# A mixture-of-experts opening in another order: four down tiles ahead of the small expert's first tiles

## The chip, the cores and the metric

The kernel runs on one core of one Trainium2 chip. The metric is the device time of one execution in microseconds; the time of a kernel is the median of its runs.

## What is computed

Two layers of a decoder trunk over 256 tokens of 1024 columns, in float32. The part that the change touches is the end of the second layer, a top-2-of-8 mixture of experts:

```python
def swiglu(x, w_gate, w_up, w_down):
    return (jax.nn.silu(x @ w_gate) * (x @ w_up)) @ w_down

def moe_swiglu(x, w_router, w_gate, w_up, w_down):
    logits = (x @ w_router).astype(jnp.float32)
    top_vals, top_idx = lax.top_k(logits, TOP_K)
    top_w = jax.nn.softmax(top_vals, axis=-1)
    gates = jnp.sum(jax.nn.one_hot(top_idx, N_EXPERTS, dtype=jnp.float32) * top_w[..., None], axis=-2)
    out = jnp.zeros_like(x)
    for e in range(N_EXPERTS):
        out = out + gates[..., e:e + 1].astype(x.dtype) * swiglu(x, w_gate[e], w_up[e], w_down[e])
    return out
```

Each expert has a gate and an up matrix of 1024 x 3584 and a down matrix of 3584 x 1024.

## The kernel before

The experts are taken in pairs ("duos"): a **wide** one, for up to 128 gathered tokens, and a **small** one, for up to 64. Expert 0 is always the first wide one. Which expert is the first small one is known only when the router's counts have been ranked; VectorE then writes the names into `job_int` and raises `ids_ready`. The 3584 hidden columns are cut into four blocks of 896. A block of a duo is a step of 24 weight tiles: 4 gate and 4 up tiles of the wide expert, its 4 down tiles, and the same 12 of the small expert, whose down tiles run one step later.

A tile takes this way. SyncE loads it into one of six slots `raw` (`load`, L402), as soon as the low part of the tile six before it is made (`lo_made`). ScalarE copies it to `w_hi` (four slots, L704) as its high part, when the product of the tile four before it is done (`tile_used`). VectorE makes the low part `w_lo` = `raw` - `w_hi` (three slots, L2021), when the product three tiles before is done. TensorE multiplies: a wide up or gate tile in three passes (`wide_up`, L1798), one of the small expert in two (`small_up`, L1819: its rows stand twice in `x_two`, as high and as low halves), a wide down tile in three (`wide_down`, L1835), a small down tile in two (`small_down`, L1871). An up or gate tile is 128 x 1792 floats (896 KB), a down tile 128 x 2048 (1024 KB), a block's fourth down tile half of that. The tiles go through all engines in one fixed order, by number, so a tile's place in the order sets when each engine meets it.

Tiles are numbered within a step (`tile_at`); the opening has numbers 4 to 23. Before the change these are: 4 to 7 the gate tiles of expert 0, 8 to 11 its up tiles, 12 to 15 the gate tiles of the first small expert, then alternating 16, 18, 20, 22 the down tiles of expert 0 and 17, 19, 21, 23 the up tiles of the small expert. Tile 24 is the first of the next step. Numbers in the text below are these.

Between the products stand, for the wide expert: `silu_wide` on ScalarE (`e_silu_made`), `hidden_wide` on VectorE (L2480), `turn_wide` on TensorE (7 transposes, L1772, `hidT_ready`), `turned_wide` on ScalarE (`hidT_hi`, L1075) and `low_wide` on VectorE (`hidT_lo`, L2485); the down product needs both. For the small expert: `gather_small` on TensorE (L1732, into a bank of PSUM), then `gathered_small` on ScalarE (L1045) and on VectorE (L2453), which write `x_two`. `clear_wide` zeroes the two banks that hold the wide expert's sums. `count_pairs` and `share_routes` on VectorE belong to the routing. The order around the change on SyncE is these lines:

```python
sp.wait_ge(ids_ready, 1)
first_small = sp.value_load(job_int[0:1, MOST:MOST + 1], min_val=0, max_val=EXPERTS - 1)
for k in range(4):
    up(eg, first_small, 0, k, 12 + k, None, None)
second_half(0, first_small, 0, None, None)
```

Of the kernel before, what the change touches and what calls it, by code (L numbers as in the profile page):

```python
# [113 lines left out]
def trunk(nc, x, p, rel_bias, final_norm, e_norm_mix, e_w_in, e_conv_w, e_sinks, e_w_out,  # L114
# [11 lines left out]
    with ExitStack() as ctx:  # L126
# [214 lines left out]
        def size_of(i, opening=False, final=False):  # L341


            if i >= STEP_TILES:
                return TILE if final and i != STEP_TILES + 3 else TILE // 2 if final else UP
            if final and i >= 16:
                return UP if i < 20 else TILE if i < 23 else TILE // 2
            if i >= 16:
                return UP if i % 2 else TILE if i < 22 else TILE // 2
            return UP if opening else {5: TILE, 7: TILE, 12: TILE, 14: TILE // 2}.get(i, UP)  # L350
# [44 lines left out]
        def _(sp):  # L395
# [108 lines left out]
            for k in range(4):  # L504
                if k == 2:
                    for t in range(TT):
                        sp.wait_ge(rows_scaled, t + 1)
                        sp.dma_start(xn_dram[t * P:(t + 1) * P, :], xn[:, t]).then_inc(xn_stored, 16)
                up(eu, 0, 0, k, 8 + k, None, None)
            sp.wait_ge(ids_ready, 1)  # L510
            first_small = sp.value_load(job_int[0:1, MOST:MOST + 1], min_val=0, max_val=EXPERTS - 1)
            for k in range(4):
                up(eg, first_small, 0, k, 12 + k, None, None)
            second_half(0, first_small, 0, None, None)
# [177 lines left out]
        def _(act):  # L692
# [348 lines left out]
            def gathered_small(j=None):  # L1041

                act.wait_ge(gather_ready, 3 if j is None else 3 * j + 3)
                for k in range(KC):
                    ins = act.activation(x_two[:, k, 0:SMALL], bank[6][:, k * SMALL:(k + 1) * SMALL], ACT.Copy,  # L1045
                                         scale=gainT[:, k, 4:5])
                ins.then_inc(xg_hi_made, 1)
# [147 lines left out]
            def opening():  # L1195
# [4 lines left out]
                st(8, None, None)  # L1200
                gathered_small()
                st(9, None, None)
                for i in range(10, 14):
                    st(i, None, None)
                turned_wide(None, None)
                st(14, None, None)
                second_half(None, None)
# [37 lines left out]
        def _(pe):  # L1245
# [481 lines left out]
            def gather_small():  # L1727

                pe.wait_ge(pick_made, 2 * TT)
                for c in range(KC):  # L1730
                    for t in range(TT):
                        mm = pe.matmul(bank[6][:, c * SMALL:(c + 1) * SMALL], xn[:, t, c * P:(c + 1) * P],  # L1732
                                       pick_s[:, t], start=t == 0, stop=t == TT - 1)
# [235 lines left out]
            for k in range(4):  # L1969
                wide_up(2, k, 8 + k, None, None)  # L1970
                if k == 0:
                    gather_small()
# [3 lines left out]
            clear_wide()  # L1976
            small_up(0, 0, 12, None, None)
            small_up(0, 1, 13, None, None)
            turn_wide(None, None)
            small_up(0, 2, 14, None, None)  # L1980
            small_up(0, 3, 15, None, None)
            last = last_duo(pe)

            with pe.Fori(0, last) as j:
                with pe.Fori(1, BLOCKS) as b:
                    second_half(j, b + (-1))
                    first_half(b, j)
                second_half(j, BLOCKS - 1, turn_next=True)
                first_half(BLOCKS, j, first=True)
            for b in range(1, BLOCKS):  # L1990
                second_half(last, b - 1, placing=b == 2)
                first_half(b, last)
            final_half(last, BLOCKS - 1)
# [12 lines left out]
        def _(ve):  # L2006
# [442 lines left out]
            def gathered_small(j=None):  # L2449

                ve.wait_ge(xg_hi_made, 3 if j is None else 3 * j + 3)
                for k in range(KC):
                    ins = ve.scalar_tensor_tensor(out=x_two[:, k, SMALL:P], in0=bank[6][:, k * SMALL:(k + 1) * SMALL],  # L2453
# [127 lines left out]
            gathered_small()  # L2581
# [3 lines left out]
            lo(11)  # L2585
            lo(12)
            lo(13)
            low_wide(None, None)
# [51 lines left out]
```

## Time and profile before

| | us |
|---|---|
| three runs of the kernel before | 1379.65, 1381.65, 1383.87 |
| median | 1381.65 |
| span of the profiled execution | 1383.7 |
| PE busy | 1331.8 (96%) |
| DVE busy | 1147.2 (83%) |
| ACT busy | 990.3 (72%) |
| DMA moved | 447.36 MB, mean 323 GB/s over the span |

PE is TensorE, DVE VectorE, ACT ScalarE, POOL GpSimd, SP SyncE. The profile gives one execution with its span from the first to the last instruction; its device time is not listed apart from the three runs. Busy shares are means over stages with different limits: the first third of the span is the first layer and the attention, the rest is the expert stage, about 460 to 1345 us. Matmul ends are modelled, so a busy PE is not PE at its peak. Times are microseconds from the span's start.

### The profile page before, as it was taken

To read this page: it belongs to the slowest core of one execution; us is meant where nothing else is said; L and a number is where in the kernel's file an instruction comes from. 1 tells how busy PE (TensorE), PEld (TensorE's weight loads), DVE (VectorE), ACT (ScalarE), POOL (GpSimd) and SP (SyncE) were. 2 spreads that over 40 slices of the span, in tenths; PEclk is the share of its full clock that TensorE was granted. 3 is DMA by queue.
4 is the path that set the end of the run, shared out by engine and by line. 5 is a ranking of instruction groups with operands and counts; after the bars stand their busy time and mean duration, and the time that the engine had idled before them with its cause. 6 is when DMAs were issued, how large, how long until landed. Compare 5 with 4: busy or idle time off the path is not lost.

```text
span 1383.7 us, 19518 instructions
## 1 busy us (share of the span) xinstructions
PE 1331.8 (96%) x6863; PEld 1145.6 (83%) x6863; DVE 1147.2 (83%) x1052; ACT 990.3 (72%) x959; POOL 132.9 (10%) x119
## 2 busy tenths in 40 slices
PE   9999999999999999999999999999999999999987
PEld 8988888888997888878879888878888887787865
DVE  5776545467665899999999999999999999899986
ACT  5545444446455787888878878887888888787884
POOL 2000000000000088910010000000000002000000
PEclk9999999999999999999999999999999999999999
DMA  9655656567542799999999999999999999999980
GB/s 323 240 159 194 189 194 195 183 211 220 185 141 98 264 403 411 408 408 411 397 403 413 409 411 412 402 411 401 407 412 410 400 413 407 411 408 401 373 362 31
DMA packets 135590, 447.36 MB, mean 323 GB/s; under 512 B 8409, under 2 KB 30053, under 8 KB 123246
## 3 DMA queue, kind: packets, MB, share of 16 engines
q1 hardware_dynamic: 130560, 430.99, 81.3%
q0 software_dynamic: 3072, 8.91, 1.9%
q10 hardware_dynamic: 1902, 6.71, 1.4%
q8 instruction: 34, 0.56, 0.2%
q14 instruction: 22, 0.18, 0.0%
HBM read 438.04 MB, written 8.54 MB: 323 GB/s over the span
## 4 chain that ended last, share of the span: by engine, by line
PE 54%; DMA 18%; DVE 15%; issue 8%; ACT 4%; SPq 1%; ACTq 0%; DVEq 0%
PE banks L1249 16%; PE banks L1798 14%; DVE w_lo L2021 11%; DMA raw<-in_o_exp_gate 9%; PE banks L1283 6%; DMA raw<-in_o_exp_down 5%; PE banks L1557 4%; PE banks L1871 4%; PE banks L1819 4%; ACT w_hi L704 3%; DMA raw<-in_o_exp_up 2%; DMA raw<-in_e_w_in 1%; PE banks L1782 1%; SPq L402 1%; PE banks L1835 1%
## 5 line engine op out<-in xcount | busy, mean ns | idle before, releaser
L2021 DVE TENSOR_TENSOR w_lo<-raw,w_hi 128x1792 fp32r<-128x1792 f32 (+1 forms) x454 | 919.2, 2064 | 119.4 <-PE banks L1249 49.8
L704 ACT ACTIVATE w_hi<-raw 128x1792 fp32r<-128x1792 f32 (+1 forms) x454 | 784.6, 1737 | 270.9 <-PE banks L1249 79.7
L1819 PE MATMUL banks<-w_lo,x_hi 128*128 128x448 f32 x512 | 131.0, 378 | 16.3 <-DVE w_lo L2021 15.8
L1798 PE MATMUL banks<-w_hi,x_hi 128*128 128x448 f32 x512 | 128.0, 372 | 0.0
L1819 PEld LDWEIGHTS banks<-w_lo,x_hi 128*128 128x128 f32 x512 | 91.4, 188 | 42.0 <-DVE w_lo L2021 35.9
L1819 PE MATMUL banks<-w_hi,x_hi 128*128 128x448 f32 x512 | 125.7, 368 | 0.3 <-ACT w_hi L704 0.2
L1798 PE MATMUL banks<-w_lo,x_hi 128*128 128x448 f32 x512 | 125.7, 367 | 0.1
L1798 PE MATMUL banks<-w_hi,x_lo 128*128 128x448 f32 x512 | 125.3, 366 | 0.0
L1249 PE MATMUL banks<-w_hi,x_lo 128*128 128x512 f32 (+1 forms) x304 | 108.6, 357 | 0.3 <-DVE x_lo L2056 0.3
L1819 PEld LDWEIGHTS banks<-w_hi,x_hi 128*128 128x128 f32 x512 | 96.4, 189 | 14.3 <-ACT w_hi L704 1.4
L1249 PE MATMUL banks<-w_hi,x_hi 128*128 128x512 f32 (+1 forms) x304 | 108.1, 356 | 0.0
L1249 PE MATMUL banks<-w_lo,x_hi 128*128 128x512 f32 (+1 forms) x304 | 108.1, 356 | 0.0
L1798 PEld LDWEIGHTS banks<-w_lo,x_hi 128*128 128x128 f32 x512 | 95.9, 188 | 9.5 <-DVE w_lo L2021 1.1
L1798 PEld LDWEIGHTS banks<-w_hi,x_lo 128*128 128x128 f32 x512 | 96.2, 188 | 8.2
L1798 PEld LDWEIGHTS banks<-w_hi,x_hi 128*128 128x128 f32 x512 | 93.7, 188 | 8.7
L1835 PE MATMUL banks<-w_lo,m_hi 128*128 128x512 f32 x224 | 64.1, 400 | 1.6 <-DVE w_lo L2021 1.3
L1871 PE MATMUL banks<-w_hi,m_hi 128*128 128x512 f32 x224 | 64.2, 402 | 0.8 <-DVE m_hi L2508 0.8
L1249 PEld LDWEIGHTS banks<-w_hi,x_lo 128*128 128x128 f32 x304 | 57.5, 189 | 8.9 <-DVE x_lo L2056 0.7
L1249 PEld LDWEIGHTS banks<-w_lo,x_hi 128*128 128x128 f32 x304 | 57.5, 189 | 8.1
L1249 PEld LDWEIGHTS banks<-w_hi,x_hi 128*128 128x128 f32 x304 | 57.5, 189 | 8.1
L1835 PE MATMUL banks<-w_hi,m_hi 128*128 128x512 f32 x224 | 63.3, 398 | 0.9 <-ACT m_hi L1075 0.9
L1835 PE MATMUL banks<-w_hi,m_lo 128*128 128x512 f32 x224 | 63.1, 395 | 0.1
(343 smaller groups left out, 1863.6 us busy)
## 6 DMA issues: line engine op xcount, KB each, us to landing
raw<-in_o_exp_gate SPq DMA_DIRECT2D x128, 896.0 KB, 8.0
raw<-in_o_exp_up SPq DMA_DIRECT2D x128, 896.0 KB, 9.1
raw<-in_o_exp_down SPq DMA_DIRECT2D x96, 1024.0 KB, 8.5
raw<-in_o_exp_down SPq DMA_DIRECT2D x32, 512.0 KB, 7.7
raw<-in_o_w_qkv SPq DMA_DIRECT2D x12, 1024.0 KB, 5.8
raw<-in_e_ffn_gate SPq DMA_DIRECT2D x11, 1024.0 KB, 5.3
raw<-in_e_ffn_up SPq DMA_DIRECT2D x11, 1024.0 KB, 5.2
raw<-in_e_ffn_down SPq DMA_DIRECT2D x11, 1024.0 KB, 5.0
```

The lines of the kernel that those rows point to most:

```text
L402: sp.dma_start(raw[:, slot, 0:src.shape[1] * src.shape[2]].rearrange("p (c n) -> p c n", c=src.shape[1]), src)\
L704: act.activation(w_hi[:, at % HI, 0:size], raw[:, at % RAW, 0:size], ACT.Copy).then_inc(hi_made, 1)
L1249: mm = pe.matmul(dst, stat_hl[a], mov_hl[b], start=start and i == 0, stop=stop and i == 2)
L1283: mm = pe.matmul(dst, both(w, ALL, k, slice(f * P, (f + 1) * P))[s], both(XHL, ALL, k)[m], start=start and (k, i) == (0, 0), stop=(k, i) = ...
L1557: mm = pe.matmul(bank[4 + b][:, :], (ffn_hi, ffn_lo)[s][parity][:, c + kk, t * P:(t + 1) * P], w[m][:, kk, half * HALF:(half + 1) * HALF], ...
L1782: mm = pe.transpose(turned[:, q * P:(q + 1) * P], src[:, chunk_of(q)], ident)
L1798: mm = pe.matmul(bank[first + f][:, 0:CUT // 2], x[:, 2 * k + kk, 0:P], w[:, kk, f * (CUT // 2):(f + 1) * (CUT // 2)], start=start and kk ...
L1819: mm = pe.matmul(bank[first + f][:, 0:CUT // 2], x_two[:, 2 * k + kk, :], w[:, kk, f * (CUT // 2):(f + 1) * (CUT // 2)], start=start and k ...
L1835: mm = pe.matmul(bank[6 + half], (hidT_hi, hidT_lo)[s][:, 2 * k + kk, :], w[m][:, kk, half * HALF:(half + 1) * HALF], start=False, stop=en ...
L1871: mm = pe.matmul(bank[4 + half], hid_two[:, 2 * k + kk, :], w[m][:, kk, half * HALF:(half + 1) * HALF], start=False, stop=end, skip_group_ ...
L2021: ve.tensor_tensor(w_lo[:, at % LO, 0:size], raw[:, at % RAW, 0:size], w_hi[:, at % HI, 0:size], ALU.subtract)\
```

## The change

The opening's order becomes: 4 to 11 as before, **12 to 15 the four down tiles of expert 0**, 16 to 19 the gate tiles and 20 to 23 the up tiles of the first small expert. The wait for `ids_ready` stands ahead of tile 16 instead of tile 12. `gather_small` runs behind the last up tile of expert 0 instead of behind the first, into another bank (4 instead of 6), and behind `clear_wide`. TensorE's loops are cut between steps at another place: the opening now contains the whole second half, so a loop body is `first_half`, `second_half` of one block instead of the second half of one block and the first of the next. ScalarE and VectorE change their own order to match.

```diff
--- before.py
+++ after.py
@@ -341,13 +341,15 @@
         def size_of(i, opening=False, final=False):
 
 
+            if opening:
+                return {12: TILE, 13: TILE, 14: TILE, 15: TILE // 2}.get(i, UP)
             if i >= STEP_TILES:
                 return TILE if final and i != STEP_TILES + 3 else TILE // 2 if final else UP
             if final and i >= 16:
                 return UP if i < 20 else TILE if i < 23 else TILE // 2
             if i >= 16:
                 return UP if i % 2 else TILE if i < 22 else TILE // 2
-            return UP if opening else {5: TILE, 7: TILE, 12: TILE, 14: TILE // 2}.get(i, UP)
+            return {5: TILE, 7: TILE, 12: TILE, 14: TILE // 2}.get(i, UP)
 
         def chunk_of(q):
 
@@ -507,11 +509,14 @@
                         sp.wait_ge(rows_scaled, t + 1)
                         sp.dma_start(xn_dram[t * P:(t + 1) * P, :], xn[:, t]).then_inc(xn_stored, 16)
                 up(eu, 0, 0, k, 8 + k, None, None)
+            for k in range(4):
+                down(0, 0, k, 12 + k, None, None)
             sp.wait_ge(ids_ready, 1)
             first_small = sp.value_load(job_int[0:1, MOST:MOST + 1], min_val=0, max_val=EXPERTS - 1)
             for k in range(4):
-                up(eg, first_small, 0, k, 12 + k, None, None)
-            second_half(0, first_small, 0, None, None)
+                up(eg, first_small, 0, k, 16 + k, None, None)
+            for k in range(4):
+                up(eu, first_small, 0, k, 20 + k, None, None)
             last = last_duo(sp)
             with sp.Fori(0, last) as j:
                 wide, small = wide_of(j), small_of(j)
@@ -1041,8 +1046,9 @@
             def gathered_small(j=None):
 
                 act.wait_ge(gather_ready, 3 if j is None else 3 * j + 3)
+                src = bank[4 if j is None else 6]
                 for k in range(KC):
-                    ins = act.activation(x_two[:, k, 0:SMALL], bank[6][:, k * SMALL:(k + 1) * SMALL], ACT.Copy,
+                    ins = act.activation(x_two[:, k, 0:SMALL], src[:, k * SMALL:(k + 1) * SMALL], ACT.Copy,
                                          scale=gainT[:, k, 4:5])
                 ins.then_inc(xg_hi_made, 1)
 
@@ -1197,14 +1203,21 @@
                 for i in range(4, 8):
                     st(i, None, None)
                 silu_wide(None, None)
-                st(8, None, None)
-                gathered_small()
-                st(9, None, None)
-                for i in range(10, 14):
+                for i in range(8, 12):
                     st(i, None, None)
                 turned_wide(None, None)
-                st(14, None, None)
-                second_half(None, None)
+                gathered_small()
+                for i in range(12, 19):
+                    st(i, None, None)
+                used(19, None, None)
+                gate_copy()
+                split_at(19 + HI, None, None)
+                st(20, None, None)
+                st(21, None, None)
+                used(23, None, None)
+                up_copy()
+                split_at(22 + HI, None, None)
+                split_at(23 + HI, None, None)
 
             gathered(0)
             projected(0)
@@ -1729,7 +1742,7 @@
                 pe.wait_ge(pick_made, 2 * TT)
                 for c in range(KC):
                     for t in range(TT):
-                        mm = pe.matmul(bank[6][:, c * SMALL:(c + 1) * SMALL], xn[:, t, c * P:(c + 1) * P],
+                        mm = pe.matmul(bank[4][:, c * SMALL:(c + 1) * SMALL], xn[:, t, c * P:(c + 1) * P],
                                        pick_s[:, t], start=t == 0, stop=t == TT - 1)
                 mm.then_inc(gather_ready, 1)
 
@@ -1968,28 +1981,32 @@
             pe.wait_ge(proj_made, 4)
             for k in range(4):
                 wide_up(2, k, 8 + k, None, None)
-                if k == 0:
-                    gather_small()
+            clear_wide()
+            gather_small()
+            turn_wide(None, None)
+            for k in range(4):
+                wide_down(k, 12 + k, None, None)
             pe.wait_ge(e_silu_made, 1)
             pe.wait_ge(xg_hi_made, 3)
             pe.wait_ge(xg_lo_made, 3)
-            clear_wide()
-            small_up(0, 0, 12, None, None)
-            small_up(0, 1, 13, None, None)
-            turn_wide(None, None)
-            small_up(0, 2, 14, None, None)
-            small_up(0, 3, 15, None, None)
+            for k in range(4):
+                small_up(0, k, 16 + k, None, None)
+            for k in range(4):
+                small_up(2, k, 20 + k, None, None)
             last = last_duo(pe)
 
             with pe.Fori(0, last) as j:
-                with pe.Fori(1, BLOCKS) as b:
-                    second_half(j, b + (-1))
+                with pe.Fori(1, BLOCKS - 1) as b:
                     first_half(b, j)
+                    second_half(j, b)
+                first_half(BLOCKS - 1, j)
                 second_half(j, BLOCKS - 1, turn_next=True)
                 first_half(BLOCKS, j, first=True)
-            for b in range(1, BLOCKS):
-                second_half(last, b - 1, placing=b == 2)
+                second_half(j, BLOCKS)
+            for b in range(1, BLOCKS - 1):
                 first_half(b, last)
+                second_half(last, b, placing=b == 1)
+            first_half(BLOCKS - 1, last)
             final_half(last, BLOCKS - 1)
             small_down(0, 0, last, BLOCKS)
             small_down(1, 1, last, BLOCKS)
@@ -2449,8 +2466,9 @@
             def gathered_small(j=None):
 
                 ve.wait_ge(xg_hi_made, 3 if j is None else 3 * j + 3)
+                src = bank[4 if j is None else 6]
                 for k in range(KC):
-                    ins = ve.scalar_tensor_tensor(out=x_two[:, k, SMALL:P], in0=bank[6][:, k * SMALL:(k + 1) * SMALL],
+                    ins = ve.scalar_tensor_tensor(out=x_two[:, k, SMALL:P], in0=src[:, k * SMALL:(k + 1) * SMALL],
                                                   scalar=gainT[:, k, 4:5], in1=x_two[:, k, 0:SMALL], op0=ALU.mult, op1=ALU.subtract)
                 ins.then_inc(xg_lo_made, 1)
 
@@ -2578,14 +2596,14 @@
             lo(7)
             count_pairs()
             lo(8)
-            gathered_small()
             lo(9)
             lo(10)
             hidden_wide(None, None)
             lo(11)
+            low_wide(None, None)
+            gathered_small()
             lo(12)
             lo(13)
-            low_wide(None, None)
             lo(14)
             share_routes()
             for i in range(15, 20):
```

On SyncE, the queue that issues the loads, between the up tiles of expert 0 and the loop over the duos. Before:

```order
L402 DMA raw<-in_o_exp_up 128x2x896 [waits lo_made] x2
L511 TENSOR_LOAD job_int [waits ids_ready]
L511 ISA x2
L402 ISA [waits lo_made]
L402 DMA raw<-in_o_exp_gate 128x2x896
...
L402 DMA raw<-in_o_exp_down 128x2048 [waits lo_made]
L402 DMA raw<-in_o_exp_up 128x2x896 [waits lo_made]
...
L402 DMA raw<-in_o_exp_down 128x1024 [waits lo_made]
L402 DMA raw<-in_o_exp_up 128x2x896 [waits lo_made]
L332 TENSOR_LOAD job_int [waits count_ready]
```

and now:

```order
L404 DMA raw<-in_o_exp_up 128x2x896 [waits lo_made] x2
L404 DMA raw<-in_o_exp_down 128x2048 [waits lo_made] x3
L404 DMA raw<-in_o_exp_down 128x1024 [waits lo_made]
L515 TENSOR_LOAD job_int [waits ids_ready]
L515 ISA x2
L404 ISA [waits lo_made]
L404 DMA raw<-in_o_exp_gate 128x2x896
...
L404 DMA raw<-in_o_exp_up 128x2x896 [waits lo_made] x4
L332 TENSOR_LOAD job_int [waits count_ready]
```

The four down loads now stand ahead of the wait for the experts' names, and the small expert's eight loads behind it.

On VectorE, from the count of pairs to the low parts of the next step (w_lo is a tile's low part; L2453 is the small rows, L2480 the hidden rows, L2485 their turned low half). Before:

```order
L2421 TENSOR_SCALAR job_int<-work 1x1 [waits vec_step]
L2021 TENSOR_TENSOR w_lo<-raw,w_hi 128x1792 [waits hi_made,tile_used]
L2453 SCALAR_TENSOR_TENSOR x_hi<-banks,gainT,x_hi 128x64 [waits xg_hi_made]
...
L2021 TENSOR_TENSOR w_lo<-raw,w_hi 128x1792 [waits hi_made,tile_used] x2
L2480 TENSOR_TENSOR work<-work,banks 128x896 [waits e_silu_made,tile_used]
...
L2021 TENSOR_TENSOR w_lo<-raw,w_hi 128x2048 [waits hi_made,tile_used]
L2485 TENSOR_TENSOR m_lo<-banks,m_hi 128x896 [waits hidT_hi_made]
```

and now:

```order
L2438 TENSOR_SCALAR job_int<-work 1x1 [waits vec_step]
L2038 TENSOR_TENSOR w_lo<-raw,w_hi 128x1792 [waits hi_made,tile_used]
L2038 TENSOR_TENSOR w_lo<-raw,w_hi 128x2048 [waits hi_made,tile_used] x2
L2498 TENSOR_TENSOR work<-work,banks 128x896 [waits e_silu_made,tile_used]
L2038 TENSOR_TENSOR w_lo<-raw,w_hi 128x2048 [waits hi_made,tile_used]
L2503 TENSOR_TENSOR m_lo<-banks,m_hi 128x896 [waits hidT_hi_made]
L2471 SCALAR_TENSOR_TENSOR x_hi<-banks,gainT,x_hi 128x64 [waits xg_hi_made]
...
L2038 TENSOR_TENSOR w_lo<-raw,w_hi 128x1024 [waits hi_made,tile_used]
```

The small rows moved from ahead of tile 12's low part to ahead of tile 15's, behind the turned hidden rows.

On TensorE, behind the last up product of expert 0 (L1862, now L1875, is the clearing; L1772, now L1785, turns the hidden rows; L1745 gathers the small rows). Before:

```order
L1862 MATMUL banks<-x_hi,zeros_r 128x512 [waits xg_lo_made,xg_hi_made,e_silu_made]
...
L1819 MATMUL banks<-w_hi,x_hi 128x448 [waits hi_made]
...
L1819 MATMUL banks<-w_lo,x_hi 128x448 [waits lo_made]
...
L1772 MATMUL banks<-cst,work 128x128 [waits e_hid_made]
...
L332 TENSOR_LOAD job_int [waits count_ready]
```

and now:

```order
L1875 MATMUL banks<-x_hi,zeros_r 128x512 x2
L1745 MATMUL banks<-work,xn 128x64 [waits pick_made]
...
L1785 MATMUL banks<-cst,work 128x128 [waits e_hid_made]
...
L1848 MATMUL banks<-w_hi,m_hi 128x512 [waits hi_made,hidT_hi_made]
...
L1848 MATMUL banks<-w_hi,m_lo 128x512 [waits hidT_lo_made]
...
L1832 MATMUL banks<-w_hi,x_hi 128x448 [waits xg_lo_made,hi_made,xg_hi_made,e_silu_made]
```

The turned hidden rows are followed at once by the down products that need them; the small expert's products, which stood around the turn, come behind.

## Rows read from the trace of the kernel before

**Rows 1.** The page, 40 equal slices of the span: DMA busy tenths and rate.
```profile
DMA  9655656567542799999999999999999999999980
GB/s 323 240 159 194 189 194 195 183 211 220 185 141 98 264 403 411 408 408 411 397 403 413 409 411 412 402 411 401 407 412 410 400 413 407 411 408 401 373 362 31
```

**Rows 2.** Windows: busy time of each engine in one step of the expert stage.
```profile
core 0: us, PE busy (x) PEld busy (x) DVE busy (x) ACT busy (x) POOL busy (x), PEclk, DMA share, GB/s
511.00:565.00 54.00, 52.26 (x250) 44.52 (x249) 51.26 (x31) 44.70 (x33) 46.47 (x46) 1.00 1.02 411
```

**Rows 3.** Waits of SyncE's queue: who waited for whom, total, times, longest.
```profile
SPq L511 <- DVE job_int L2411: 8.0, 1, 8.0
```

**Rows 4.** Timeline of SyncE: start, length, what is issued.
```profile
448.52 7.20 SPq L402 DMA_DIRECT2D raw<-in_o_exp_up  x2
464.68 2.30 SPq L402 DMA_DIRECT2D raw<-in_o_exp_gate  x4
...
476.49 0.35 SPq L402 DMA_DIRECT2D raw<-in_o_exp_down  x1
...
488.43 0.37 SPq L402 DMA_DIRECT2D raw<-in_o_exp_up  x1
```

**Rows 5.** Windows of the opening; the last two columns are DMA share and GB/s.
```profile
460.00:465.00 5.00, 5.00 (x29) 4.28 (x28) 4.86 (x13) 3.49 (x3) 0.00 (x0) 1.00 0.00 0
465.00:469.00 4.00, 4.00 (x33) 3.92 (x33) 3.86 (x8) 0.00 (x0) 0.00 (x0) 1.00 0.77 249
469.00:480.00 11.00, 10.94 (x53) 9.22 (x52) 8.80 (x13) 8.34 (x12) 0.00 (x0) 1.00 1.03 414
...
495.00:499.00 4.00, 4.00 (x20) 3.48 (x19) 3.84 (x5) 2.90 (x2) 3.84 (x3) 1.00 0.98 342
```

**Rows 6.** Timeline of VectorE: start, length of the group, line, count; idle before in brackets.
```profile
453.03 4.49 DVE L2021 TENSOR_TENSOR w_lo<-raw,w_hi 128x2048 fp32r<-128x2048 f32 x2
...
458.47 2.03 DVE L2021 TENSOR_TENSOR w_lo<-raw,w_hi 128x1792 fp32r<-128x1792 f32 x1
...
461.21 2.02 DVE L2021 TENSOR_TENSOR w_lo<-raw,w_hi 128x1792 fp32r<-128x1792 f32 x1
...
463.94 3.94 DVE L2021 TENSOR_TENSOR w_lo<-raw,w_hi 128x1792 fp32r<-128x1792 f32 x2
...
468.68 2.03 DVE L2021 TENSOR_TENSOR w_lo<-raw,w_hi 128x1792 fp32r<-128x1792 f32 x1
472.90 1.62 DVE L2453 SCALAR_TENSOR_TENSOR x_hi<-banks,gainT,x_hi 128x64 fp32r<-128x64 f32 x8 [2.20 <-ACT x_hi L1045]
...
478.31 1.08 DVE L2480 TENSOR_TENSOR work<-work,banks 128x896 f32<-128x896 f32 x1
...
488.31 0.36 DVE L2427 TENSOR_SCALAR work<-work 128x8 f32<-128x8 f32 x2
488.58 9.50 DVE L2021 TENSOR_TENSOR w_lo<-raw,w_hi 128x2048 fp32r<-128x2048 f32 x5
```

**Rows 7.** Timeline of ScalarE, the small rows and the turned hidden rows.
```profile
471.14 1.73 ACT L1045 ACTIVATE x_hi<-banks,gainT 128x64 fp32r<-128x64 f32 x8
...
484.17 0.89 ACT L1075 ACTIVATE m_hi<-banks 128x896 fp32r<-128x896 f32 x1
```

**Rows 8.** Timeline of TensorE: gather, turn, two passes of a down product.
```profile
464.20 3.68 PE L1732 MATMUL banks<-work,xn 128*128 128x64 f32 x32
...
479.45 1.10 PE L1772 MATMUL banks<-cst,work 128*128 128x128 f32 x7
...
490.09 1.09 PE L1835 MATMUL banks<-w_hi,m_hi 128*128 128x512 f32 x4
491.02 1.07 PE L1835 MATMUL banks<-w_hi,m_lo 128*128 128x512 f32 x4
```

**Rows 9.** Chain that ended last: start, length, what; loads count from issue to landing.
```profile
464.68 4.77 DMA raw<-in_o_exp_gate
...
498.11 8.99 DMA raw<-in_o_exp_up
...
572.62 2.44 PE banks L1798 x12
```

## The prediction

> **What bounds the kernel now.** I read the page's 40 slices first. From slice 14 on, the DMA engines are busy in nine tenths or more of each slice, at about 400 GB/s, and slices 11 and 12 before it fall to 141 and 98 GB/s [rows 1]. So the expert stage streams weights, and a hole in the stream stands right at its opening. The windows come next: in a step of the stage (24 tiles, some 54 us) the DMA share is 1.02 at 411 GB/s, while VectorE is busy 51.3 of 54 us and TensorE 52.3 [rows 2]. The three are close, but the stream is the one that never pauses; VectorE leaves a little room in each step. Time won in the hole is therefore kept to the end only if the queue is then never empty, and time lost by the engines in the opening is paid only once the queue has run dry.
>
> Now the hole. SyncE issues up tiles 10 and 11 at 448.52 and about 455.3 and then waits 8.0 us for the experts' names [rows 3, 4]. That wait ends at 463.7, and the four small gate tiles 12 to 15 go from 464.68 on [rows 4]. Nothing moves between 460 and 465; the four microseconds after that carry 249 GB/s, and from 469 on 414 [rows 5]. 249 GB/s over 4 us is 996 KB, which takes 2.4 us at 412 GB/s: the full stream effectively starts at 466.6, that is 1.9 us behind the issue of tile 12. I use these two numbers, 412 GB/s and 1.9 us, below. An up or gate tile (917,504 bytes) then takes 2.23 us, a down tile (1,048,576) 2.55, the fourth down tile, half as large, 1.27.
>
> **The change part by part.** The tiles, their bytes and the products are the same in number; nothing is added or removed. What moves is the order, and the name wait goes from ahead of tile 12 to ahead of tile 16.
>
> *The name wait.* A load into the ring of six needs the low part of the tile six before it. VectorE ends those of tiles 6 to 11 at 457.52, 460.5, 463.23, 465.9, 467.9 and 470.7 [rows 6]. So without the name wait tile 12 can go at 457.55, 13 at 460.55, 14 at 463.3, and 15 only at 465.95, 1 us before it went anyway (the issues of 12 to 15 fill 464.68 to 466.98). The 8.0 us are worth 7.1 us for one tile, 4 for the next, 2 for the third. Tile 16, now dynamic, has its name since 463.7 and waits for its slot alone, as before.
>
> *What follows in the ring.* I carry the new order through with the durations of before.
> TensorE ends tile 8 at 464.20. It now goes straight on with 9 to 11 (2.44 us each [rows 9], with 0.15 us for a low part) to 471.7, clears, and gathers the small rows afterwards, 3.68 us [rows 8], to 475.6. VectorE no longer stops 2.20 us for the small rows ahead of tile 12 [rows 6]: its low parts of 12 and 13 (2.2 us each) end at 472.85 and 475.05, and it makes the hidden rows (1.08) by 476.1. TensorE turns them (1.10 [rows 8]), ScalarE copies them (0.89 [rows 7]) by 478.2, and VectorE, which has meanwhile done tile 14 (478.25), makes their low half by 479.3. ScalarE's small-row copies (1.73 [rows 7]) end at 479.8, VectorE's (1.62) at 481.4. The down products start at 478.2 with 0.93 per pass [rows 8] and end tiles 12 to 15 at 481.1, 483.9, 486.7 and 488.1. A low part needs the product three tiles back, so VectorE ends 15 at 482.6, 16 at 486.0, 17 at 488.75 and 18, behind the 0.36 us of routing [rows 6], at 491.0. Its waits here are 0.6, 1.4 and 0.8 us: what was 2.20 us of idle becomes 2.8.
> The issues of tiles 18 to 24 come out at 472.9, 475.1, 478.3, 482.65, 486.1, 488.85 and 491.05; before, tile 18 went at 476.49, tile 23 at 488.43 [rows 4]. The lead of 3.6 us at tile 18 is gone at tile 23.
>
> *The stream.* Start is the later of issue plus 1.9 and the end of the tile ahead. Ends: tile 12 462.0, 13 465.0, 14 467.75, 15 469.1, 16 472.0, 17 474.9, 18 477.1, 19 479.3, 20 482.4, 21 486.8, 22 490.2, 23 493.0. From tile 24 on the queue is never empty. The gaps between them add up to 6.9 us. Before, the gap was one of 7.15 us (459.45 to 466.6) and tile 23 ended at 466.6 + 11.01 MB / 412 GB/s = 493.3. **The hole is mostly cut in pieces, not closed**: 0.3 us of lead.
>
> *Two corrections, both on the gain's side.* The stretch 495 to 499 moves 342 GB/s [rows 5], 0.7 us of lost bytes while the queue was deep; the new stream is shallower there and I take this as regained. Tile 28, issued at 498.11, landed 8.99 us later, at 507.10 [rows 9]; the new stream ends its data at 504.1 and lands it at about 504.8, 2.3 us sooner. This second reading also counts queueing, so it is the upper end. Between 0.3 and 2.3 I take 1.0, the lead and the lost bytes, since only these are bytes.
>
> *The compute side.* VectorE did tiles 18 to 22 in 9.50 us from 488.58, ending at 498.08 [rows 6]; the new order has five equal tiles (1.94 each) and ends at 498.75. That is 0.7 us late, and TensorE now reads its loop count just ahead of the next block, where before this stood beside a wait; I put 1 us on it (on SyncE the step from the names, 463.7, to the issue at 464.68 is of that size). Both are paid only if the queue runs dry: tile 28 had 8.99 us from issue to landing where tile 12, behind an empty queue, had 4.77 [rows 9], so 4.2 us of queue covers them, and VectorE's 2.7 spare microseconds per step [rows 2] recover them. I cost them at nothing. ScalarE's copy of the small expert's gate sums now waits for tile 19 (about 494.6) instead of 15; behind it stands the high part of tile 23, made by 497.2 and wanted at 499.6, so this is free too. The tail behind the last load, the POOL routing (0.4 us later, needed a block and more later) and the bank of the gather cost nothing either. The loops on TensorE are cut at another place, with the same products.
>
> **Sum.** The profiled execution has a span of 1383.7 us, 2.05 above the median of the three runs, 1381.65; what lies around the span is not shown, so I move the median: 1381.65 - 1.0 = 1380.6. Bounds: 7.15 us if no gap stays (1374.5), and 0.7 to 1.7 us lost if the engines' lateness is paid in full (1383.4).
>
> **The rivals.** *The hole closes.* If the low parts of tiles 15 to 17 do not wait as I reckon, the stream runs on from 459.45: 1374.5. For it speaks that the name wait does go; against it that SyncE's next wait, for the ring, stood behind it all along [rows 4, 6]. Chance 0.08.
> *The queue drains faster than 412.* The lead is 493.3 against 493.0, and both ends depend on the rate: the old stream has 10.09 MB more than the new one's last tile to move from 466.6, the new one is tied to the issue at 488.85. At 418 GB/s both end together, above that the change loses; the 414 of [rows 5] leaves 0.2 us. This gives 1381.7, no change, if the loss at 495 to 499 also recurs. Chance 0.22. The Trainium skill, page "DMA: Bandwidth & Descriptors", section "Where 436 GB/s comes from", puts the ceiling at 435 GB/s and so speaks against the change: by it (an estimate) tile 23 would end at 491.9 before and 492.9 now, 1.0 us later, 1382.7. The trace does not bear that out: the deep queue moved 411 to 414 [rows 2, 5].
> *The down products come late.* Everything that used to lie beside products of the small expert (turn 1.10, copy 0.89, low half 1.09, small rows 1.73 and 1.62) now stands between the up products and the first free slot. If all 6.4 us is exposed instead of 2.8 us, VectorE is 4.3 us late at tile 23. From 4.2 us on the queue is empty, and every further microsecond is lost: with TensorE's 1 us that is 1.1 lost, 1382.8; to be slower by 0.3% it would take 8.3 us. For it: TensorE had just one such wait (about 1 us) before and has little idle time. Chance 0.10 that it decides at all.
>
> **How the numbers follow.** A measurement can tell about 0.3%, 4.1 us, from no change. The forecast, 1380.6, has 0.60; the three rivals have 0.08, 0.22 and 0.10. Within 0.3% lie the forecast, the faster drain and most of the late products. Faster than 1377.5 is the closed hole and a little of the forecast: 0.10. Slower than 1385.8 is the tail of the late products: 0.04. Same: 0.86. The runs of before spread over 1379.65 to 1383.87, so a median moves by a microsecond by itself; the range is 1377.0 to 1383.6.
>
> **What would show it.** Right: tile 12 is issued near 457.6, the DMA row between 460 and 465 is no longer 0, and gaps in the stream stand instead between 482 and 491, with VectorE waiting for TensorE there; the last load lands about 1 us sooner. Wrong: no gap behind 470 (the hole is closed), or a DMA share below 1.00 in the windows after 500 (the engines set the pace), or a TensorE wait of over 3 us ahead of the first down product.

## The result and the profile after

The changed kernel takes **1408.98 us** (median of five runs, 1408.39 to 1411.55), the kernel before 1382.03 in the runs beside it: a ratio of 1.0194 [1.0179, 1.0208], 27 us **slower**. The forecast was 1380.6, in a range of 1377.0 to 1383.6. The profiled execution has a span of 1406.7.

The page's slices, which answer to [rows 1], show first where the time is not lost. Each slice is 35 us:

```profile
PEclk9999999999999999999989999998999999999999
DMA  9655555567542999999997999997999999999980
GB/s 323 231 171 191 193 181 194 193 214 231 176 133 87 330 392 410 411 409 400 410 388 295 409 411 411 397 410 285 395 412 409 403 405 403 412 408 405 403 355 31
```

From slice 14 on the stream is as full as before, with two exceptions: 295 and 285 GB/s, around 750 and 965 us; TensorE's clock dips in the second of them and just ahead of the first. Both lie far behind the edited opening.

**The opening.** SyncE issues tile 12 at 457.43 and goes on as below; the rows are start, length, what and how many (compare [rows 4]):

```profile
457.43 8.75 SPq L404 DMA_DIRECT2D raw<-in_o_exp_down  x4
467.96 7.58 SPq L404 DMA_DIRECT2D raw<-in_o_exp_gate  x4
478.22 11.07 SPq L404 DMA_DIRECT2D raw<-in_o_exp_up  x4
491.78 5.87 SPq L404 DMA_DIRECT2D raw<-in_o_exp_gate  x4
499.07 0.37 SPq L404 DMA_DIRECT2D raw<-in_o_exp_up  x1
```

VectorE waits where it was reckoned to wait (its timeline; compare [rows 6]): 0.54 for the gathered rows, then 1.50 and 0.69 for TensorE.

```profile
479.77 1.62 DVE L2471 SCALAR_TENSOR_TENSOR x_hi<-banks,gainT,x_hi 128x64 fp32r<-128x64 f32 x8 [0.54 <-ACT x_hi L1051]
481.43 1.23 DVE L2038 TENSOR_TENSOR w_lo<-raw,w_hi 128x1024 fp32r<-128x1024 f32 x1
484.15 2.03 DVE L2038 TENSOR_TENSOR w_lo<-raw,w_hi 128x1792 fp32r<-128x1792 f32 x1 [1.50 <-PE banks L1848]
486.87 2.02 DVE L2038 TENSOR_TENSOR w_lo<-raw,w_hi 128x1792 fp32r<-128x1792 f32 x1 [0.69 <-PE banks L1848]
...
489.08 9.97 DVE L2038 TENSOR_TENSOR w_lo<-raw,w_hi 128x1792 fp32r<-128x1792 f32 x5
```

The windows of the opening (columns as in [rows 2]; the last two are DMA share and GB/s; compare [rows 5]) show the hole gone from 460 to 469 and the stream thin from 469 to 499:

```profile
460.00:465.00 5.00, 5.00 (x25) 4.32 (x24) 4.86 (x13) 4.10 (x4) 0.00 (x0) 1.00 1.00 385
465.00:469.00 4.00, 4.00 (x20) 3.36 (x19) 3.86 (x8) 3.13 (x2) 0.00 (x0) 1.00 0.89 362
469.00:480.00 11.00, 9.77 (x63) 8.56 (x62) 10.46 (x8) 5.53 (x11) 0.00 (x0) 1.00 0.97 325
480.00:485.00 5.00, 5.00 (x24) 4.12 (x23) 3.47 (x10) 2.56 (x2) 0.00 (x0) 1.00 0.81 246
485.00:490.00 5.00, 5.00 (x25) 4.32 (x24) 4.31 (x5) 3.99 (x3) 0.68 (x1) 1.00 0.90 312
490.00:495.00 5.00, 5.00 (x27) 4.63 (x26) 5.00 (x3) 5.00 (x5) 4.84 (x3) 1.00 0.96 316
495.00:499.00 4.00, 3.97 (x19) 2.98 (x17) 4.00 (x3) 3.91 (x3) 3.84 (x3) 1.00 0.97 327
...
460.00:507.00 47.00, 44.06 (x223) 37.52 (x221) 43.80 (x49) 33.65 (x30) 17.19 (x11) 1.00 0.95 340
```

Before, the whole stretch reads:

```profile
460.00:507.00 47.00, 45.97 (x232) 38.96 (x231) 44.33 (x49) 34.85 (x31) 17.77 (x6) 1.00 0.89 349
```

349 less 340 GB/s over 47 us is 0.42 MB, 1.0 us at 412 GB/s, behind. So the opening lost about a microsecond where one was to be won. That is not the 27.

**Where they are.** TensorE's timeline at two places, one in each thin slice (start, length, instruction; idle time before it in brackets):

```profile
730.31 0.73 PE L1811 MATMUL banks<-w_hi,x_hi 128*128 128x448 f32 x1 [4.21 <-ACT w_hi L709]
735.55 1.28 PE L1811 MATMUL banks<-w_hi,x_hi 128*128 128x448 f32 x3 [4.51 <-issue]
...
962.15 0.74 PE L1811 MATMUL banks<-w_hi,x_hi 128*128 128x448 f32 x1 [4.24 <-ACT w_hi L709]
967.12 1.28 PE L1811 MATMUL banks<-w_hi,x_hi 128*128 128x448 f32 x3 [4.23 <-issue]
```

TensorE stands still for 4.2 us, does one matmul, and stands still for 4.2 to 4.5 us again. Of the second pause the profile says "issue": TensorE waits for nothing that is recorded. These are the two places where its loop over the duos (`with pe.Fori(0, last) as j`) jumps back to its start. The chain that ended last runs through the pause:

```profile
731.04 4.51 issue
735.55 3.72 PE banks L1811 x11
```

What it does to the rest, in windows of 2 us:

```profile
730.00:732.00 2.00, 0.73 (x1) 0.50 (x2) 0.69 (x1) 0.22 (x1) 0.00 (x0) 0.50 1.02 409
732.00:734.00 2.00, 0.00 (x0) 0.00 (x0) 0.00 (x0) 0.00 (x0) 0.00 (x0) 0.50 1.04 416
734.00:736.00 2.00, 0.45 (x2) 0.41 (x2) 0.00 (x0) 0.00 (x0) 0.00 (x0) 0.50 0.98 397
736.00:738.00 2.00, 2.00 (x7) 1.78 (x6) 0.00 (x0) 0.00 (x0) 0.00 (x0) 0.50 0.46 177
738.00:740.00 2.00, 2.00 (x13) 1.87 (x13) 0.00 (x0) 0.00 (x0) 0.00 (x0) 0.88 0.00 0
740.00:742.00 2.00, 2.00 (x12) 1.85 (x12) 1.29 (x2) 1.87 (x2) 0.00 (x0) 1.00 0.00 0
...
744.00:746.00 2.00, 2.00 (x11) 1.82 (x10) 1.97 (x3) 2.00 (x2) 0.00 (x0) 1.00 0.76 176
```

The stream runs on until about 737 from what was issued. Then VectorE and ScalarE have nothing, no slot of the ring comes free, and from 737 to 744 nothing moves. TensorE, which did one matmul between 726 and 735, comes back at a granted clock of 0.50, its lower level of 1.2 GHz, and has 2.4 GHz back between 738 and 740. A step without a jump, and the steps behind each of the two jumps, against [rows 2]:

```profile
511.00:565.00 54.00, 53.17 (x260) 46.85 (x259) 52.37 (x32) 46.42 (x34) 46.41 (x45) 1.00 1.02 409
...
728.00:782.00 54.00, 47.18 (x223) 41.68 (x224) 42.49 (x26) 38.25 (x28) 0.00 (x0) 0.91 0.84 322
...
964.00:1018.00 54.00, 50.88 (x241) 44.76 (x241) 44.08 (x27) 37.92 (x28) 0.00 (x0) 0.94 0.84 322
```

The first is as before. In each of the others, 411 less 322 GB/s over 54 us is 4.8 MB, 11.7 us at 412 GB/s; twice that is 23 of the 27 us.

**What TensorE waits for.** The page's list of DMA queues has one of kind "instruction", q8, whose packets changed. That it carries TensorE's code is seen in experiment 5 below, which edits TensorE's program alone and moves this row again. After, and then before:

```profile
q8 instruction: 54, 0.88, 0.3%
```

```profile
q8 instruction: 34, 0.56, 0.2%
```

0.88 MB / 54 is 16 KB a packet. Up to the loop, one packet is fetched for every 257 instructions that the trace counts (a matmul is two, weight load and product; register and semaphore instructions count too). Counted so, with each loop taken once, TensorE's program has about 8,890 instructions before and 9,410 after: some 35 and 37 packets. So about 18 of after's 54 are fetched a second or third time. In the window 700 to 1140 us, all inside the loop, before has no packet at all; after has

```profile
q8 instruction: 17, 0.28, 0.3%
```

The loop body before is 1,104 instructions, with the inner loop counted once; after it is 1,630, since `first_half(BLOCKS - 1, j)` and the last two `second_half` are written out behind the inner loop. The reading so far: it no longer stays whole in TensorE's instruction store, and each jump back waits for code.

### The profile page after: what moved, and what is told of

Read it like the earlier page. It is cut to its first block, busy times and chain, and to the rows that moved or that the text cites. A ratio compares the mean times of both kernels' runs of the same rounds, so it can differ in the third digit from the quotient of the medians.

```text
span 1406.7 us, 19490 instructions
## 1 busy us (share of the span) xinstructions
PE 1336.0 (95%) x6863; PEld 1149.4 (82%) x6863; DVE 1147.4 (82%) x1052; ACT 990.2 (70%) x959; POOL 133.8 (10%) x119
## 4 chain that ended last, share of the span: by engine, by line
PE 55%; DMA 16%; DVE 15%; issue 8%; ACT 5%; SPq 1%; ACTq 0%; DVEq 0%
PE banks L1262 15%; PE banks L1811 15%; DVE w_lo L2038 11%; DMA raw<-in_o_exp_gate 8%; DMA raw<-in_o_exp_down 7%; PE banks L1296 5%; PE banks L1570 4%; PE banks L1832 4%; PE banks L1884 3%; ACT w_hi L709 3%; PE banks L1848 2%; DMA raw<-in_e_w_in 1%; PE banks L1795 1%; SPq L404 1%; DVE work L2509 1%
## 5 line engine op out<-in xcount | busy, mean ns | idle before, releaser
L709 ACT ACTIVATE w_hi<-raw 128x1792 fp32r<-128x1792 f32 (+1 forms) x454 | 784.2, 1737 | 264.6 <-PE banks L1262 79.7
```

The source lines that it names most:

```text
L709: act.activation(w_hi[:, at % HI, 0:size], raw[:, at % RAW, 0:size], ACT.Copy).then_inc(hi_made, 1)
```

## The experiments

All kernels keep the tiles and products of the one they are made from, apart from the narrow matmuls added in 5 to 11. "Pause" is a TensorE wait without a recorded cause at a jump back.

**1. After's opening, before's loop.** The rest of duo 0 is written out on TensorE, and the loop over the duos runs from 1 with before's body:

```diff
-            with pe.Fori(0, last) as j:
-                with pe.Fori(1, BLOCKS - 1) as b:
-                    first_half(b, j)
-                    second_half(j, b)
...
+            with pe.Fori(1, last) as j:
+                with pe.Fori(1, BLOCKS) as b:
+                    second_half(j, b + (-1))
+                    first_half(b, j)
+                second_half(j, BLOCKS - 1, turn_next=True)
+                first_half(BLOCKS, j, first=True)
```

> The changed kernel with its new opening, but TensorE's outer loop cut back to the old length: the first duo is written out ahead of it, and the loop body is again two steps (1104 instructions instead of 1630). Theory A (the long loop body does not stay in TensorE's instruction store, so each of the two jumps back waits for code): the loss goes, 1380 to 1382 us, no instruction loads between about 720 and 1100 us beyond those of straight code. Rival R1 (the new opening itself costs the time): 1409 us, as the changed kernel. Rival R2 (the jump costs because it lands ahead of a first half, where the engine has no slack): 1381 us too; it is told apart by the next run.

1384.87 us, ratio 1.0014 [1.0004, 1.0025], no pause: some 3 us above the expected range, but 24 of the 27 us are gone. The opening is not the loss; the loop is.

**2. Before's opening, a long loop.** The last inner step is written out, 1,633 instructions:

```diff
-                with pe.Fori(1, BLOCKS) as b:
+                with pe.Fori(1, BLOCKS - 1) as b:
                     second_half(j, b + (-1))
                     first_half(b, j)
+                second_half(j, BLOCKS - 2)
+                first_half(BLOCKS - 1, j)
```

> The kernel before, its opening untouched, with one step of the inner loop written out, so that the outer loop body has 1633 instructions and still jumps back to a second half. Theory A: 1404 to 1408 us, two TensorE pauses of about 9 us at the jumps, instruction loads all through the loop. R1 (opening): 1382 us, no change. R2 (where the jump lands): 1382 us, no change.

1382.54 us, ratio 0.9997 [0.9988, 1.0006], no pause, no packet fetched in the loop between 700 and 1140. As long a loop as after's costs nothing here: length alone is not the cause.

**3. After with duo 0 written out ahead of its long loop**, which then jumps back once (`with pe.Fori(1, last) as j:` around after's body):

> The changed kernel with the first duo written out and the long loop body (1631 instructions) kept for the rest, so the outer loop jumps back once instead of twice. Theory A: half of the loss stays, 1394 to 1397 us, one pause of about 9 us. R1 (opening): 1409 us. R2 (where the jump lands): 1395 us.

1383.31 us, ratio 1.0014 [1.0000, 1.0029], no pause: missed. The same body with the same place to land was free.

**4. Before with its inner loop unrolled**, 2,156 instructions:

```diff
-                with pe.Fori(1, BLOCKS) as b:
-                    second_half(j, b + (-1))
+                for b in range(1, BLOCKS):
+                    second_half(j, b - 1)
```

> The kernel before with the inner loop written out whole: 2156 instructions per turn of the outer loop, two jumps back. If the price is one per jump back (theory A), it is as the long loop above, 1404 to 1408 us. If every step that is not in the store pays when it is fetched (A2, straight code costs too), it is above that by a third, 1412 us or more. R1: 1382 us.

1391.64 us, ratio 1.0063 [1.0047, 1.0078], packets fetched all through the loop, and one pause for each jump (waits of TensorE: total, times, longest):

```profile
PE banks L1835 <- issue: 10.7, 2, 5.4
```

So such a pause is not tied to after's code, but it cost a third of what was expected.

What 1 to 4 leave: the pause depends on length and on something that differs between 2, 3 and after. The place of the loop in the 16 KB packets does. A loop of 1,630 instructions touches seven packets or eight, according to where it begins. The next seven kernels move the code of after, before or experiment 2 and change nothing else, by narrow matmuls in the warm-up at the start of the program (N = 60 here):

```diff
                 pe.matmul(bank[1][:, 0:P], zeros_r[:, :], zeros_r[:, :], start=True, stop=True)
+            for i in range(N):
+                pe.matmul(bank[1][0:8, 0:8], zeros_r[:, 0:8], zeros_r[:, 0:8], start=True, stop=True)
```

**5. After, moved by 120 instructions.**

> After, with 60 narrow matmuls (120 instructions) more in TensorE's warm-up at the start of the program; the loop, its length and everything in the expert stage as in after, only each instruction of TensorE lies 120 instructions later in the code. Theory P (the code comes in packets of 256 instructions, some seven of them stay at hand with the one being fetched, and a jump back is free only if every packet that the loop touches is still there): after's loop of 1630 instructions touches eight packets as it lies now (packets 21 to 28, as far as the trace lets them be counted) and seven when moved by 120; so no pause at the two jumps, no packets fetched in the loop between its first and last turn, 41 packets or so on the instruction queue in place of 54, and 1383 to 1389 us (the opening's own worth plus up to 3 us of the added warm-up). Rival L (it is the loop's length, or where the jump lands, at the start of a tile's first half): two pauses of about 9 us and 1409 to 1413 us as before.

1383.67 us, ratio 1.0004 [0.9996, 1.0013], no pause. Its packets, against 54:

```profile
q8 instruction: 37, 0.61, 0.2%
```

And TensorE at the first jump, where a second half ends and the first half follows at once:

```profile
725.53 0.97 PE L1834 MATMUL banks<-w_lo,x_hi 128*128 128x448 f32 x4
726.34 0.97 PE L1813 MATMUL banks<-w_hi,x_hi 128*128 128x448 f32 x4
```

The same product waited 4.21 us in after, put down there to ScalarE's high part (L709). Here it starts with no wait, while ScalarE is no earlier: in both traces its two high parts end about 4 us after TensorE's last product (at 730.2 and 730.6). So that releaser is a coincidence, and after's first pause is a fetch like its second.

**Sixty dummy matmuls take away 25 of the 27 us.**

**6. Experiment 2, moved by 120.**

> Before, with the long loop of experiment 2 (one inner step written out, 1633 instructions, two jumps back, 1382.5 us without a pause), and the same 60 narrow matmuls in the warm-up. Theory P: the loop, which touched seven packets, touches eight when moved by 120 instructions: two pauses of 4 to 9 us, packets fetched all through the loop (50 or more on the instruction queue), 1395 to 1412 us. Rival L: no pause, 1382 to 1386 us.

1391.20 us, ratio 1.0065 [1.0050, 1.0079], under the expected range; 55 packets, one pause at each jump, of 5.9 and 5.7 us. The same padding that cures after makes the harmless loop pause.

**7. Before, moved by 120**, the control.

> Before, with the same 60 narrow matmuls in the warm-up and nothing else: the control of the two others. Both theories: the loop of 1104 instructions touches five or six packets, no pause; 1382 to 1386 us, the difference to before being the price of the added matmuls themselves (60 of about 0.055 us by the nearest row, 3.3 us, less what the wait behind them hides).

1382.67 us, ratio 1.0003 [0.9994, 1.0013]. The padding itself costs nothing that can be measured.

**8. After, moved by 200.**

> After, with 100 narrow matmuls (200 instructions) more in the warm-up in place of the 60 of experiment 5. Theory P: the loop again touches eight packets, so packets are fetched all through it (52 or more on the instruction queue) and each of the two jumps back pauses TensorE; but it now begins some 60 instructions before the end of a packet instead of a few, and the about 30 matmuls there (some 7 us) cover the fetch of the packet behind it: one pause of 4 to 6 us for each jump in place of two, no fall of the whole stream to nothing for 6 us, and 1389 to 1394 us (the price of experiments 4 and 6). If the two pauses of each jump in after have nothing to do with the place in the packet, 1405 to 1411 us; if any shift of the code helps (rival: after's code lies badly at one place only), 1382 to 1386 us.

1382.91 us, ratio 1.0025 [0.9996, 1.0054]; no pause in the profiled run, 37 packets: missed. But its seven runs reach from 1380.64 to 1394.24, two of them 1390 and 1394, and the profiled one is the fastest of them. By the count this loop reaches only some 25 instructions into its eighth packet.

**9. Experiment 2, moved by 148**, so that its loop begins where after's does in a packet.

> Before, with the long loop of experiments 2 and 6 and 74 narrow matmuls (148 instructions) in the warm-up, so that this loop begins at the same place in a packet as after's (a few instructions before its end). Theory P: two pauses of about 4.5 us at each jump, 9 us in all, the clock at its lower level between them, and 1401 to 1411 us, as after, though the opening of the expert stage is that of before. Rival (the loss of 27 us needs after's opening or its order of the two halves): one pause for each jump and 1389 to 1394 us as in experiment 6.

1399.18 us, ratio 1.0131 [1.0106, 1.0157]: slightly under the expected range, but with after's double pause, now with before's opening and before's order of the halves:

```profile
708.52 1.22 PE L1837 MATMUL banks<-w_hi,m_hi 128*128 128x512 f32 x2 [5.81 <-issue]
713.59 1.01 PE L1837 MATMUL banks<-w_hi,m_hi 128*128 128x512 f32 x2 [3.85 <-issue]
```

**10. After, moved by 40.**

> After, with only 20 narrow matmuls (40 instructions) in the warm-up. Theory P: after's loop begins a few instructions before the end of a packet; 40 instructions put its beginning into the next packet, it touches seven, and the pauses are gone: 1382 to 1386 us, 42 packets or fewer on the instruction queue. If the border lies more than 40 instructions further on: 1389 to 1394 us or, as after, 1409 us.

1384.39 us, ratio 1.0010 [0.9998, 1.0022], 37 packets, no pause. Forty instructions are enough.

**11. After, moved by 228.**

> After, with 114 narrow matmuls (228 instructions) in the warm-up, 28 more than in experiment 8: its loop then begins at the same place in a packet as the loop of experiment 6, and ends some 30 to 50 instructions into its eighth packet instead of at its first few. Theory P: the one pause for each jump that experiment 8 was to show: one of 5 to 6 us, 50 or more packets on the instruction queue, 1389 to 1394 us. If experiment 8 had no pause because it touches the eighth packet too late for the next fetch to have begun at the jump, that is the whole difference between the two. If after's loop pauses only at its own place (rival), 1382 to 1386 us.

1396.90 us, ratio 1.012 [1.0067, 1.0174], above the expected range, and the four runs are 1390.99, 1392.84, 1400.97 and 1406.63. The profiled one (1392.84) paused at the first jump only; at the second nothing was fetched. TensorE's timeline at the first, with 15 matmuls between the two waits:

```profile
730.89 1.19 PE L1813 MATMUL banks<-w_hi,x_hi 128*128 128x448 f32 x4 [4.05 <-issue]
...
736.04 0.62 PE L1797 MATMUL banks<-cst,scores 128*128 128x128 f32 x4 [0.57 <-issue]
```

**What follows.** Taking the border of a packet to lie a dozen instructions behind the start of after's loop (one matmul is done there between the pauses) and 256 instructions to a packet (257 by the fetches above), the counts are:

| kernel | body | packets touched | pauses per jump | us |
|---|---|---|---|---|
| before | 1,104 | 5 | none | 1382 |
| 1, 7 | 1,104 | 5, 6 | none | 1384.9, 1382.7 |
| 2 | 1,633 | 7 | none | 1382.5 |
| 3 | 1,631 | 7 | none | 1383.3 |
| 5, 10 | 1,630 | 7 | none | 1383.7, 1384.4 |
| 8 | 1,630 | 8, the last by 25 | none in the profile | 1382.9 |
| 11 | 1,630 | 8, the last by 55 | one jump of two | 1396.9 |
| 6 | 1,633 | 8 | one | 1391.2 |
| 9 | 1,633 | 8, begins near a border | two | 1399.2 |
| after | 1,630 | 8, begins near a border | two | 1409.0 |
| 4 | 2,156 | 9 | one | 1391.6 |

Seven packets stay; with the eighth the first is gone when the loop comes back to it. The step from seven to eight is shown by 5, 6 and 10, which change the place alone; the border itself is inferred. The reason proposed is that the ninth is fetched ahead into the place of the first, so that 8 and 11 hang on whether this fetch has begun at the jump. The lists of packets bear it out. Between its two jumps (726 to 955 us) after fetches nine packets for a loop that touches eight. Experiment 11 fetches one packet just ahead of its first jump (700 to 724 us), where it pauses, then eight (725 to 950 us) and none ahead of its second jump, where it does not pause; the profiled run of 8 fetches none ahead of either. After, and the two stretches of 11:

```profile
q8 instruction: 9, 0.15, 0.3%
...
q8 instruction: 1, 0.02, 0.3%
...
q8 instruction: 8, 0.13, 0.2%
```

This is seen in single executions; no kernel moved that fetch alone. The Trainium skill, page "Runtime: NRT & Kernel Launch", section "Instruction fetch mechanics", gives TensorE's store as 128 KiB, refilled in order in blocks of 16 KiB or 256 instructions: eight blocks. The packets and the step from seven to eight agree with it. The same section lets only targets inside a window of two pages escape a fetch; before's jumps go back over five packets with none fetched, so for TensorE the trace does not bear that out.

The price of a packet can be read too. Where one matmul or two stand between the pauses, their starts are 735.55 - 730.31 = 5.2 and 967.12 - 962.15 = 5.0 us apart in after and 713.59 - 708.52 = 5.1 in experiment 9: one packet, beside a stream of some 410 GB/s. In experiment 11 the same interval, 736.04 - 730.89 = 5.1, is nearly filled by 15 matmuls at the low clock, and only 0.57 is left to wait.

The 27 us then split as follows, with medians (after and 9 are from other sets of runs than 6 and 7; the kernel before took 1382.0 to 1382.9 in them, so each share is good to some 0.5 us):

- First packet, one pause per jump: (1391.20 - 1382.67) / 2 = 4.3 us (experiment 6 against 7).
- Second packet, where the loop begins just ahead of a border: (1399.18 - 1391.20) / 2 = 4.0 us (9 against 6).
- The rest of after: (1408.98 - 1399.18 - 1.0) / 2 = 4.4 us per jump, the 1.0 being 5 against 7. Here the loop lands on a first half instead of a second. One execution of experiment 11 fits this size: it missed once, nearly without the second pause, and its span, 1391.1, is 8.8 over that of experiment 5, 1382.3; 4.3 + 4.4 is 8.7.

For this third part VectorE's timelines give a hint, its idle time behind the first pause. After, and experiment 9:

```profile
740.71 0.62 DVE L2509 TENSOR_TENSOR work<-work,banks 128x448 f32<-128x448 f32 x1 [10.01 <-ACT work L1094]
```

```profile
717.51 4.27 DVE L2025 TENSOR_TENSOR w_lo<-raw,w_hi 128x1792 fp32r<-128x1792 f32 x2 [8.31 <-PE banks L1837]
```

Landing on a second half, VectorE resumes with two low parts at once; landing on a first half, with the small expert's gate sums (L2509), which TensorE turns and ScalarE copies first. The two idle times differ by 1.7 us; whether that is 1.7 of the 4.4 was not tried, and where the rest goes stays open.

No kernel of the study is measurably faster than before.

## Why the prediction was wrong

**The step that failed** is the last sentence of the compute side: "The loops on TensorE are cut at another place, with the same products." It was costed at nothing, without naming what hides it. The products are the same, but the code is not: 526 instructions more in the loop body. With the new place of the loop in the packets that is about 25 us, shown by experiments 5 and 10, which change nothing else. The page before listed the q8 packets, and their absence between 700 and 1140 us was there to be read; [rows 1 to 9] hold no line on it. No rival covered it: the one that ended slower stopped at 1382.8.

**What held.** Issue times, against the forecast: tile 12 457.43 (457.55), the four up tiles of the small expert within 478.22 to 489.29 (478.3 for the first and 488.85 for the last, and an issue fills 0.35), tile 24 491.78 (491.05). VectorE ends the low part of tile 15 at 482.66 (482.6) and its waits are 0.54 + 1.50 + 0.69 = 2.73 us (2.8). The step that reads the loop count cost 0.49 us of TensorE's wait where 1 was put. The hole is cut in pieces, not closed, and the rival that closes it falls with the rows of 480 to 499.

**A term that was mis-sized.** The stream's gaps were reckoned with 412 GB/s for every tile. In the new order the queue is shallow and the rows of 480 to 495 carry 246 to 316 GB/s at a share of 0.81 to 0.96, while the deep queue before carried 414 at 1.03 [rows 5]. Rate divided by share falls from 402 to between 304 and 347: a busy engine moves less. It is not the shallow queue alone: from 460 to 469, where the down tiles come one at a time, the rows still give 385 and 407. The cause was not tried. And 495 to 499, where 0.7 us was to be regained, carries 327 GB/s against 342 before. So instead of 1.0 us of gain, the opening is 1.0 us behind at 507; experiment 5 against 7 gives the same 1.0, within the spread of the runs. Without the pauses the verdict would have been "no change", as forecast, by a sum whose sign was wrong.

**The sign that was named.** "A DMA share below 1.00 in the windows after 500" was to show the forecast wrong, and the step with the jump has 0.84. The text meant engines that are late from the opening on; in fact the steps without a jump run as before (409 GB/s, above).

## What to carry to other kernels

When a change writes out a part of a device loop, count the instructions of the new body on each engine as well as its products, and look at the instruction queue of the trace inside the loop: no packets there means that the loop is resident, and the change can end that. On TensorE here seven packets of 16 KB were free and the eighth cost 4 to 13 us at a jump that missed, so near that size the verdict on a change can be turned by 40 instructions ahead of the loop; time a version moved by half a packet before judging the edit itself.

## What the runs showed of the hardware

- A jump back on TensorE costs nothing that the profile shows when its loop lies within seven instruction packets, and 5.7 to 5.9 us of standstill at each jump when it lies in eight (before, 2, 5 and 10 against 6).
- If the loop begins just ahead of a packet's border (after, 9), there are two standstills of 3.9 to 5.8 us at a jump, and the products behind them start 5.0 to 5.2 us apart.
- At the margin, with the eighth packet touched by its first few dozen instructions, the same kernel paused at one jump and not at the next, and its runs reach from 1390.99 to 1406.63 us (experiment 11).
- In after a standstill of 9 us in TensorE cost 12 us of the stream: the ring emptied, 7 us passed with no byte moved, and TensorE resumed at 1.2 GHz.
- The up and gate tiles that were issued singly moved fewer bytes per busy microsecond than a deep queue: 246 GB/s at a share of 0.81, against 414 at 1.03; the down tiles issued singly moved 385 at 1.00. The cause is open.
